# Queries and keys of a small hybrid attention layer, turned by DMA transposes instead of by TensorE

## The chip, the cores and the metric

The kernel runs on one core of one Trainium2 chip. The metric is the device time of one execution in microseconds (us); lower is better.

## What is computed

One layer with 256 positions of width 1024: an attention mixer of three branches, each with its own keys and values, and a SwiGLU feed-forward part, all in float32. Cut to the lines that matter here:

```python
(q_n, k_c, v_c, k_s, v_s, k_w, v_w, g_n, q_m, k_m, v_m, q_x,
 gate_nsa, gate_moba, gate_mem) = split_columns(h @ w_in)
# k_c, v_c: compressed blocks; k_s: selected; k_w: window; q_m, k_m: MoBA; q_x: memory queries
logits = jnp.einsum('bghtd,bgcd->bghtc', q, kc).astype(jnp.float32) * SCALE + bias      # compressed keys
logits = jnp.einsum('bghnqd,bgnkd->bghnqk', qb, kb).astype(jnp.float32) * SCALE + bias[:, :, None]
logits = jnp.einsum('bhqd,bhkd->bhqk', qc, k_own).astype(jnp.float32) * SCALE + bias    # MoBA, own block
logits = jnp.einsum('bhtd,bhmd->bhtm', q, mk).astype(jnp.float32) * SCALE               # memory
```

Each logit is a sum over the 64 channels of a head, so TensorE wants queries and keys with channels on the partitions. The projections leave them with positions on the partitions, and each must be turned.

## The kernel before, in words

The large products are float32 made of two float32r parts. For each 256 weight rows by up to 512 columns (a *sub*, numbered v), SP loads 1 MB *units* of two subs into `raw` (`plain`, line 364 of the helper `unit`), ScalarE rounds them into `wh` (`hi_to`, L532), VectorE takes the remainder into `wl` (`lo_to`, L836), and TensorE runs twelve matmuls (`sub`, L1221 to L1223). A load into one of the four slots of `raw` waits until VectorE has made the low parts of the unit that was there (`free_slot`, on `lo_done`). A block is four subs: blocks 0 to 3 and 5 (B_TAIL) are the attention columns of w_in, 4 (B_MEMKV) the keys and values of the memory, and the gates follow.

After each block ScalarE writes its first 128 rows into `pat` (memory: `kvm`), and VectorE the others; `ev[0]` and `ev[1]` count this. TensorE turns 128x128 tiles by its transpose against `ident` (`qk_batch`, L1334). There are eight batches of four such tiles. Batch 0 are the compressed keys and values; its result is read from PSUM directly. The other seven are pairs of queries or of keys: ScalarE copies each from PSUM to `qt` or `kt` (`evac_qk`, L619). TensorE does them between subs: batches 0, 1, 2 in block 2, batch 3 in block 3, 4 and 5 in block 4, 6 in block 5, and 7 (memory queries) after the first gate sub.

Then the scores of the compressed keys (`compressed_scores`, L1376), then a loop of 24 jobs n, one head each: `scores` (L1413, for two jobs at even n), bias and maximum on VectorE (L1052, L1060, L1062), exponentials on ScalarE (L707), the reciprocal on VectorE (L1075 or L1072), the factor on GpSimd (L489, `p_done`), the transpose of the probabilities on TensorE (`turn`, L1427, one n later), its copy on ScalarE (L685), and `values` (L1464) each fourth job. Between them TensorE does one gate sub for each n. MoBA jobs are n 0 to 3, memory 4 to 7, then the NSA branches.

Every engine runs its instructions in program order. SP's order of DMAs is written out by hand: all weight loads are its, and in the feed-forward part also eleven DMA transposes (`cross`, L434) of 16-bit planes. There GpSimd takes the float32 activations apart into a plane of low and one of high halves (L505, `planes`), SP's DMA turns both (into `crossed`), and GpSimd joins the halves (L510, two copies, into `at`). GpSimd's program in the attention part is short: a memset of `vcz` (L475), two copies for the bias of the compressed scores once `tb` is loaded (L480), a memset of `pcz` (L484), and then L489 for each job.

Of the kernel before, what the change touches and what calls it, by code (L numbers as in the profile page):

```python
# [27 lines left out]
U16 = mybir.dt.uint16  # L28
# [4 lines left out]
P = 128  # L33
# [111 lines left out]
def build_layer(nc, a, out, g_scratch):  # L145
# [13 lines left out]
    with ExitStack() as ctx:  # L159
        def sb(name, shape, dt=F32, stack=ctx):  # L160
            return stack.enter_context(nc.sbuf_tensor(name, shape, dt))
# [43 lines left out]
        with ExitStack() as s:  # L205
# [34 lines left out]
            gsig = sb("gsig", [P, TILES, 3 * NSA_H], F32, s)  # L240
            jst = sb("jst", [P, 5, JOBS, TILES], F32, s)
        with late:
# [42 lines left out]

        qk_pe, qk_ev = sem("qk_pe"), [sem("qk_ev0"), sem("qk_ev1")]

# [37 lines left out]

        def turned_pairs(beta):

            kind, first = QK_BATCHES[beta]
            return (qt if kind == "q" else kt)[:, first:first + 2, :]

        def qk_bank(beta):

            bank = ob[:] if beta == QK_LAST else sbank[:, beta % 2]
            return bank.rearrange("p (a n) -> p a n", a=2)

# [18 lines left out]
        def _(sp):  # L354
# [43 lines left out]
            sp.wait_ge(g_stored, 16)  # L398
            sp.dma_start(tb[:], bass.AP(g_scratch.tensor, 0, [[1, P], [G_W, BIAS_H], [1, SEQ]])).then_inc(tb_d, 16)
            projection(B_TAIL)  # L400
            u = 2 * B_GATE
            for gate_blocks, weights in (((2, 3, 4, 5), (w_moba, w_mem)), ((0, 1), ())):
                for b in gate_blocks:
                    for half in range(2):
                        plain(u, w_in, 4 * half, C_GATES + SLICE * b)
                        u += 1
                for w in weights:
                    unit(u, u % RAW, [(raw[:, u % RAW, 2 * n:2 * n + 2, :], w[:, :, SLICE * n:SLICE * n + SLICE])
                                      for n in range(2)])
                    u += 1  # L410
# [47 lines left out]
        def _(pool):  # L458
# [60 lines left out]
        def _(act):  # L519
# [95 lines left out]

            def evac_qk(beta):

                act.wait_ge(qk_pe, beta + 1)
                nc.scalar.activation(turned_pairs(beta), qk_bank(beta), ACT.Copy).then_inc(qk_ev[beta % 2], 1)  # L619

            evac_cols(0)
# [11 lines left out]
            hi_to(11)  # L633
            act.wait_ge(qk_pe, QK_COMPRESS + 1)
            compress_input(0)
            hi_to(12)
            evac_qk(1)
            hi_to(13)
            evac_qk(2)
            evac_cols(2)  # L640
# [4 lines left out]
            hi_to(16)  # L645
            evac_qk(3)
            for k in range(4, KD):
                mem_hi(k)
            evac_cols(3)
            hi_to(19)  # L650
            evac_qk(4)
            act.wait_ge(memd, 16)
# [4 lines left out]
            nc.scalar.preload_act_table(ACT.Tanh)  # L657
            evac_qk(5)
            act.wait_ge(ev[0], B_ATT + 3)
# [6 lines left out]
            hi_to(24)  # L666
            evac_qk(6)
            evac_cols(5)
# [25 lines left out]
            for n in range(JOBS + 2):  # L694
# [4 lines left out]
                if n < JOBS:  # L699
# [10 lines left out]
                    ins.then_inc(e_done, 1)  # L710
                if n == 0:
                    evac_qk(QK_LAST)
                if 1 <= n <= JOBS:
# [116 lines left out]
        def _(dve):  # L830
# [103 lines left out]
            def compress_input_v():  # L934

                bank = compress_bank(1)
                dve.wait_ge(qk_pe, QK_COMPRESS + 1)
                for g in range(GROUPS):
                    for jj in range(2):
# [3 lines left out]
                                                            [src.ap[0], [2, PAIRS], [CMP_STRIDE, NCMP]]))  # L943
                ins.then_inc(qk_ev[0], 1)

# [271 lines left out]
        def _(pe):  # L1217
# [101 lines left out]

            def qk_batch(beta, blocks_ready, sources):  # L1320
                for t in range(TILES):
                    pe.wait_ge(ev[t], blocks_ready)
                if beta >= 2:
                    pe.wait_ge(qk_ev[beta % 2], beta // 2)
                if beta == 0:
                    pe.wait_ge(constd, 16)
                if beta == 2:
                    pe.wait_ge(cmp_g, 1)
                if beta == QK_LAST:
                    pe.wait_ge(cmp_dve, 5)  # L1330
                for i, src in enumerate(sources):
                    dst = compress_bank(i) if beta == QK_COMPRESS else qk_bank(beta)[:, i]
                    for t in range(TILES):
                        ins = nc.tensor.transpose(dst[:, P * t:P * t + P], src(t), ident)  # L1334
                ins.then_inc(qk_pe, 1)

            def col(c):
                c = pat_col(c)
                return lambda t: pat[:, t, c:c + P]

            def compress_1():

                pe.wait_ge(cmp_pos, 2)
                pe.wait_ge(cmp_g, 1)
                pe.wait_ge(qk_ev[0], 1)
                pe.wait_ge(cmpd, 5 * 16)
# [35 lines left out]
            for w in (512, 512, 256):  # L1382
# [3 lines left out]
            whole_block(1, 4, 4, xh, xl)  # L1386
            whole_block(2, 8, 4, xh, xl, after={0: [lambda: qk_batch(0, 2, [col(C_KC), col(C_VC)])],
                                                1: [lambda: qk_batch(1, 1, [col(C_Q), col(C_Q + P)])],
                                                2: [lambda: qk_batch(2, 1, [col(C_Q + 2 * P), col(C_Q + 3 * P)])]})
            whole_block(3, 12, 4, xh, xl, after={1: [lambda: qk_batch(3, 3, [col(C_KS), col(C_KW)])]})  # L1390
            whole_block(B_MEMKV, 16, 4, memh, meml, ready=mem_ready,
                        after={0: [lambda: qk_batch(4, 4, [col(C_QM), col(C_QM + P)])],
                               1: [lambda: qk_batch(5, 4, [col(C_KM), col(C_KM + P)])],
                               2: [compress_1],
                               3: [add_column_groups]})
            whole_block(B_TAIL, 20, 4, xh, xl, w=ATT_TAIL,
                        after={1: [lambda: qk_batch(6, 5, [lambda t: kvm[:, t, 0:P], lambda t: kvm[:, t, P:2 * P]]), compress_2],
                               3: [compressed_scores]})
# [45 lines left out]
            def values(g):  # L1444

                if g == 0:
                    pe.wait_ge(qk_ev[1], 4)
                else:
                    pe.wait_ge(ol_done, g)
# [25 lines left out]
            for n in range(JOBS + 2):  # L1475
# [14 lines left out]
                else:  # L1490
                    gate_sub(n)
                if n == 0:
                    qk_batch(QK_LAST, 6, [col(C_QX), col(C_QX + P)])
                if 1 <= n <= JOBS:
# [141 lines left out]
```

## Time and profile before

| | |
|---|---|
| median of 3 runs | 411.39 us (411.33 to 411.42) |
| the profiled execution | 411.44 us |
| its span on the core | 409.6 us |
| TensorE matmul busy | 401.7 us (98%) |
| VectorE, ScalarE, GpSimd busy | 264.7, 233.7 and 69.8 us |
| data moved by DMA | 81.71 MB, mean 199 GB/s |
| granted TensorE clock | 0.999 |

The times in the rows below are from the start of the span. The profiled execution is 1.8 us longer than its span. An instruction's line can be that of a helper.

### The profile page before, as it was taken

The numbers are of one execution on the slowest core, as the hardware profiler recorded it, in microseconds if no ns is written. First come the engines' busy times: TensorE is split into PE (matmuls) and PEld (weight loads), VectorE is DVE, ScalarE is ACT, GpSimd is POOL, SyncE is SP. The second block draws the span as 40 slices with busy tenths as digits, with TensorE's granted clock in tenths as the row PEclk, the third lists the DMA queues.
The fourth block names the chain that finished last, engine by engine and source line by source line (L and its number), as shares of the span: only waits on it lengthen the run. The fifth ranks groups of instructions, "written<-read, shape, count | busy, mean of one in ns | idle before, by whom it ended". The sixth has DMA issues, their size and how long they took to land.

```text
span 409.6 us, 5700 instructions
## 1 busy us (share of the span) xinstructions
PE 401.7 (98%) x2026; PEld 324.1 (79%) x2026; DVE 264.7 (65%) x454; ACT 233.7 (57%) x402; POOL 69.8 (17%) x105
## 2 busy tenths in 40 slices
PE   7999999999999999999999999999999999999994
PEld 4788888877777777778888888888888888888883
DVE  2864964886767679945876874466556665655434
ACT  4763973579758667555376863545554456445422
POOL 3030030022112211220000013233322222310000
PEclk9999999999999999999999999999999999999999
DMA  8999993536535332358464569387877777765002
GB/s 287 393 342 358 382 368 115 206 102 213 199 102 180 131 104 102 115 197 321 140 206 153 205 205 258 108 228 230 230 215 205 199 207 224 223 214 205 0 2 103
DMA packets 64017, 81.71 MB, mean 199 GB/s; under 512 B 13692, under 2 KB 40872, under 8 KB 63992
## 3 DMA queue, kind: packets, MB, share of 16 engines
q1 hardware_dynamic: 62088, 76.41, 58.3%
q0 software_dynamic: 1344, 4.43, 3.3%
q10 hardware_dynamic: 560, 0.56, 0.4%
q8 instruction: 14, 0.23, 0.2%
q14 instruction: 11, 0.09, 0.1%
HBM read 77.43 MB, written 1.07 MB: 192 GB/s over the span
## 4 chain that ended last, share of the span: by engine, by line
PE 96%; DMA 2%; ACT 0%; DVE 0%; ACTq 0%; DVEq 0%; issue 0%
PE acc L1221 27%; PE acc L1223 27%; PE acc L1222 27%; PE ob L1464 3%; PE sbank L1413 3%; PE ptb L1427 2%; DMA gx<-in_gx 2%; PE acc L1535 1%; PE acc L1536 1%; PE acc L1541 1%; PE acc L1262 1%; PE acc L1266 1%; PE sbank L1334 1%; PE acc L1267 1%; PE ob L1350 0%; PE ob L1376 0%
## 5 line engine op out<-in xcount | busy, mean ns | idle before, releaser
L836 DVE TENSOR_TENSOR wl<-raw,wh 128x1024 fp32r<-128x1024 f32 (+1 forms) x126 | 156.8, 1254 | 89.7 <-ACT wh L532 89.3
L532 ACT ACTIVATE wh<-raw 128x1024 fp32r<-128x1024 f32 (+1 forms) x126 | 130.3, 1046 | 75.8 <-PE acc L1223 67.7
L1221 PE MATMUL acc<-wh,xlh 128*128 128x512 f32 (+1 forms) x352 | 138.5, 394 | 0.0
L1223 PE MATMUL acc<-wh,xlh 128*128 128x512 f32 (+1 forms) x352 | 135.8, 386 | 0.0
L1222 PE MATMUL acc<-wl,xlh 128*128 128x512 f32 (+1 forms) x352 | 135.6, 385 | 0.0
L1221 PEld LDWEIGHTS acc<-wh,xlh 128*128 128x128 f32 x352 | 66.1, 188 | 15.5 <-issue 3.2
L1223 PEld LDWEIGHTS acc<-wh,xlh 128*128 128x128 f32 x352 | 66.1, 188 | 13.5
L1222 PEld LDWEIGHTS acc<-wl,xlh 128*128 128x128 f32 x352 | 66.2, 188 | 12.3
L510 POOL COPY at<-crossed 128x512 uint16<-128x512 uint16 x22 | 23.7, 1124 | 81.0 <-DMA crossed<-planes 81.0
L489 POOL TENSOR_SCALAR sx<-sx,jst 128x256 f32<-128x256 f32 (+1 forms) x48 | 20.4, 437 | 94.5 <-DVE jst L1072 52.6
L1221 PE MATMUL acc<-wh,ah 128*128 128x512 f32 x88 | 34.2, 389 | 0.0
L1222 PE MATMUL acc<-wl,ah 128*128 128x512 f32 x88 | 34.2, 389 | 0.0
L1223 PE MATMUL acc<-wh,al 128*128 128x512 f32 x88 | 34.2, 389 | 0.0
L707 ACT ACTIVATE sx<-sx,jst 128x128 f32<-128x128 f32 (+1 forms) x40 | 17.9, 450 | 8.1 <-DVE jst L1062 8.1
L785 ACT ACTIVATE glu<-acc,rstd 128x256 f32<-128x256 f32 x22 | 10.4, 475 | 16.0 <-PE acc L1223 16.0
L1222 PEld LDWEIGHTS acc<-wl,ah 128*128 128x128 f32 x88 | 16.5, 188 | 3.5
L1223 PEld LDWEIGHTS acc<-wh,al 128*128 128x128 f32 x88 | 16.5, 188 | 3.5
L1221 PEld LDWEIGHTS acc<-wh,ah 128*128 128x128 f32 x88 | 16.5, 188 | 3.4
L505 POOL COPY planes<-glu 128x1024 uint16<-128x1024 uint16 x11 | 13.5, 1223 | 17.2 <-DVE glu L1170 17.2
L1052 DVE TENSOR_TENSOR sx<-sbank,tb 128x128 f32<-128x128 f32 (+1 forms) x40 | 12.4, 352 | 5.2 <-PE sbank L1413 4.3
L685 ACT ACTIVATE pts<-ptb 128x512 f32<-128x512 f32 x16 | 9.6, 599 | 8.4 <-PE ptb L1427 8.3
L1221 PE MATMUL acc<-wh,oh 128*128 128x512 f32 x32 | 13.0, 405 | 0.0
(196 smaller groups left out, 431.5 us busy)
## 6 DMA issues: line engine op xcount, KB each, us to landing
raw<-in_w_in SPq DMA_DIRECT2D x18, 1024.0 KB
raw<-in_w_ffn_gate SPq DMA_DIRECT2D x22, 512.0 KB
raw<-in_w_ffn_up SPq DMA_DIRECT2D x22, 512.0 KB
raw<-in_w_ffn_down SPq DMA_DIRECT2D x22, 512.0 KB
raw<-in_w_mix_out SPq DMA_DIRECT2D x4, 1024.0 KB
raw<-in_w_mem_kv SPq DMA_DIRECT2D x2, 1024.0 KB
raw<-in_w_nsa_o SPq DMA_DIRECT2D x2, 1024.0 KB
raw<-in_w_in SPq DMA_DIRECT2D x3, 512.0 KB, 8.2
```

What stands on the lines that cost most here:

```text
L489: ins = nc.gpsimd.tensor_scalar(sx[:, n % 2, lo:hi], sx[:, n % 2, lo:hi], jst[:, 4, n, t:t + 1], 1.0, ALU.mult, ALU.mult)
L505: nc.gpsimd.tensor_copy(planes[:], act_tok.bitcast(U16).rearrange("p t (n h) -> p h t n", h=2)).then_inc(planes_done, 1)
L510: ins = nc.gpsimd.tensor_copy(at[:, j].bitcast(U16).rearrange("p f (t n h) -> p h t f n", t=TILES, h=2)[:, h], crossed[:, h])
L532: nc.scalar.activation(wh[:, k, :, 0:w], raw_part(slot, part)[:, :, 0:w], ACT.Copy).then_inc(hi_done, 1)
L707: ins = nc.scalar.activation(sx[:, n % 2, lo:hic], src[:, n % 2, lo:hic], ACT.Exp, bias=jst[:, 1, n, t:t + 1], scale=SCALE, accum_out=jst[ ...
L836: nc.vector.tensor_tensor(wl[:, k, :, 0:w], raw_part(slot, part)[:, :, 0:w], wh[:, k, :, 0:w].bitcast(F32), ALU.subtract).then_inc(lo_done, 1)
L1052: nc.vector.tensor_tensor(sx[:, n % 2, c0:c1], sbank[:, n % 2, c0:c1], tb[:, bh, c1 - c0 - 1::-1], ALU.add).then_inc(dve_c, 1)
L1221: nc.tensor.matmul(bank[:, 0:w], h[:, k, c], wh[:, slot, s, 0:w], start=first, stop=False)
L1222: nc.tensor.matmul(bank[:, 0:w], h[:, k, c], wl[:, slot, s, 0:w], start=False, stop=False)
L1223: return nc.tensor.matmul(bank[:, 0:w], l[:, k, c], wh[:, slot, s, 0:w], start=False, stop=last)
L1413: ins = nc.tensor.matmul(sbank[:, side, c0:c1], qt[half_rows(side), q, P * t:P * t + P], kt[half_rows(side), k, 0:c1 - c0], start=True, st ...
L1464: ins = nc.tensor.matmul(ob[half_rows(side), c0:c1], v, p, start=(i == 0), stop=(i == count - 1))
```

## The change

The seven batches of queries and keys leave TensorE, and their copies leave ScalarE; the compressed keys and values stay (`compress_turn`). In their place, for each pair k from 0 to 6: GpSimd splits the float32 values into two 16-bit planes (`split_qk`), SP turns them by a DMA transpose (`cross_qk`), and GpSimd joins the halves into `qt` or `kt` (`join_qk`, two copies). Two buffers of planes and two of turned planes are used in turn. SP's seven transposes stand between its weight loads, two before block B_TAIL and the others after units 12, 14, 15 and 16. TensorE waits on `qk_joined`: for 2 pairs before the compressed scores, for 5 before `scores(0)` and for all 7 before `scores(4)`. The sixth and the seventh join stand before the job loop of GpSimd and at its n = 2.

```diff
+QK_PAIRS = [("q", Q_NSA), ("q", Q_NSA + 2), ("k", K_SEL), ("q", Q_MOBA), ("k", K_MOBA), ("k", K_MEM), ("q", Q_MEM)]
+QK_READY = [1, 1, 3, 4, 4, 5, 6]
+QK_NSA_Q, QK_NSA_MOBA, QK_ALL = 2, 5, 7
@@ SP
+            def cross_qk(k):
+                sp.wait_ge(qk_split, k + 1)
+                sp.dma_start_transpose(qk_crossed[k % 2].rearrange("p (b n) -> p b n", n=P),
+                                       qk_planes[k % 2]).then_inc(qk_turned[k % 2], 16)
             sp.dma_start(tb[:], ...).then_inc(tb_d, 16)
+            cross_qk(0)
+            cross_qk(1)
             projection(B_TAIL)
             u = 2 * B_GATE
                         plain(u, w_in, 4 * half, C_GATES + SLICE * b)
+                        if u in (12, 14):
+                            cross_qk(2 if u == 12 else 3)
+                        if u in (14, 15, 16):
+                            cross_qk(u - 10)
                         u += 1
@@ GpSimd
-            pool.wait_ge(qk_pe, QK_COMPRESS + 1)
+            def split_qk(k):
+                for t in range(TILES):
+                    pool.wait_ge(ev[t], QK_READY[k])
+                planes_out = qk_planes[k % 2].rearrange("p (h t n) -> p h t n", h=2, t=TILES)
+                sources = qk_sources(k)
+                for t, src in enumerate(sources):
+                    dst = planes_out if len(sources) == 1 else planes_out[:, :, t].rearrange("p h (a n) -> p h a n", a=2)
+                    ins = nc.gpsimd.tensor_copy(dst, src)
+                ins.then_inc(qk_split, 1)
+            def join_qk(k):
+                pool.wait_ge(qk_turned[k % 2], 16 * (k // 2 + 1))
+                for h in range(2):
+                    ins = nc.gpsimd.tensor_copy(turned_pairs(k).bitcast(U16).rearrange("p a (t n h) -> p h t a n", t=TILES, h=2)[:, h],
+                                                qk_crossed[k % 2].rearrange("p (h t a n) -> p h t a n", h=2, t=TILES, a=2)[:, h])
+                ins.then_inc(qk_joined, 1)
+            split_qk(0)
+            split_qk(1)
+            pool.wait_ge(cmp_in_done, 1)
             nc.gpsimd.memset(vcz, 0.0).then_inc(zeroed, 1)
+            join_qk(0)
+            join_qk(1)
+            split_qk(2)
             pool.wait_ge(tb_d, 16)
             (the two copies into tbc)
-            pool.wait_ge(qk_pe, QK_LAST - 1)
+            join_qk(2)
+            split_qk(3)
+            split_qk(4)
+            pool.wait_ge(qk_split, 5)
             nc.gpsimd.memset(pcz, 0.0).then_inc(zeroed, 1)
+            join_qk(3)
+            join_qk(4)
+            split_qk(5)
+            split_qk(6)
+            join_qk(5)
             for n, (kind, *_r) in enumerate(jobs):
+                if n == 2:
+                    join_qk(6)
@@ ScalarE
-            evac_qk(1) ... evac_qk(QK_LAST)
@@ TensorE
-            whole_block(2, 8, 4, xh, xl, after={0: [lambda: qk_batch(0, ...)], 1: [lambda: qk_batch(1, ...)], 2: [lambda: qk_batch(2, ...)]})
+            whole_block(2, 8, 4, xh, xl, after={0: [compress_turn]})
             (and so in blocks 3, 4 and 5)
                 pe.wait_ge(cmp_dve, 4)
+                pe.wait_ge(qk_joined, QK_NSA_Q)
                 if n == 0:
-                    pe.wait_ge(qk_ev[1], 3)
-                    pe.wait_ge(qk_ev[0], 4)
+                    pe.wait_ge(qk_joined, QK_NSA_MOBA)
+                if n == MOBA_H:
+                    pe.wait_ge(qk_joined, QK_ALL)
-                if n == 0:
-                    qk_batch(QK_LAST, 6, [col(C_QX), col(C_QX + P)])
```

## Rows read from the trace of the kernel before

**Rows 1.** The page: busy time and share of each engine, and the chain by engine.
```profile
PE 401.7 (98%) x2026; PEld 324.1 (79%) x2026; DVE 264.7 (65%) x454; ACT 233.7 (57%) x402; POOL 69.8 (17%) x105
...
PE 96%; DMA 2%; ACT 0%; DVE 0%; ACTq 0%; DVEq 0%; issue 0%
```

**Rows 2.** Windows: stretch and its length, busy us (instructions) by engine, clock, DMA share, GB/s.
```profile
50.00:60.00 10.00, 10.00 (x49) 8.23 (x48) 7.46 (x11) 7.08 (x13) 2.65 (x2) 1.00 1.08 373
60.00:70.00 10.00, 10.00 (x111) 8.54 (x110) 3.88 (x11) 3.80 (x8) 0.53 (x1) 1.00 0.48 165
70.00:80.00 10.00, 10.00 (x94) 9.24 (x93) 9.04 (x25) 5.33 (x8) 0.00 (x0) 1.00 0.60 210
```

**Rows 3.** Timeline of TensorE around one batch: start us, us, engine line operation.
```profile
35.74 0.39 PE L1222 MATMUL acc<-wl,xlh 128*128 128x512 f32 x1
35.96 0.39 PE L1223 MATMUL acc<-wh,xlh 128*128 128x512 f32 x1
36.19 0.60 PE L1334 MATMUL sbank<-const,pat 128*128 128x128 f32 x4
36.55 0.48 PE L1221 MATMUL acc<-wh,xlh 128*128 128x512 f32 x1
36.87 0.39 PE L1222 MATMUL acc<-wl,xlh 128*128 128x512 f32 x1
```

**Rows 4.** VectorE's timeline at the first sub of block 3.
```profile
40.80 1.23 DVE L836 TENSOR_TENSOR wl<-raw,wh 128x1024 fp32r<-128x1024 f32 x1 [5.52 <-ACT wh L532]
```

**Rows 5.** SP's timeline: start of each issue, and time until the queue took it.
```profile
37.69 3.70 SPq L399 DMA_DIRECT2D tb<-g_scratch  x1
43.63 12.82 SPq L364 DMA_DIRECT2D raw<-in_w_in  x4
...
63.19 0.39 SPq L364 DMA_DIRECT2D raw<-in_w_in  x1
```

**Rows 6.** GpSimd's timeline, with its idle time and releaser in brackets.
```profile
54.87 2.65 POOL L480 COPY tbc<-tb 128x56 f32<-128x56 f32 x2 [20.70 <-DMA tb<-g_scratch]
81.71 0.84 POOL L489 TENSOR_SCALAR sx<-sx,jst 128x128 f32<-128x128 f32 x2 [20.66 <-DVE jst L1075]
```

**Rows 7.** TensorE's timeline: last compressed score, scores(0), turn(0) with scores(2).
```profile
77.37 0.26 PE L1376 MATMUL ptb<-ckeys,qt 64*128 64x15 f32 x1
77.47 0.91 PE L1413 MATMUL sbank<-kt,qt 64*128 64x128 f32 x8
...
84.36 0.49 PE L1427 MATMUL ptb<-const,sx 128*128 128x128 f32 x3
```

**Rows 8.** The tile view of crossed, whole kernel: durations min/median/max in ns; landing in us.
```profile
L510 POOL COPY at<-crossed x22: 761/776/1751, 248.7 to 360.7; 128x512 uint16<-128x512 uint16 x22
L434 SPq DMA_TRANSPOSE crossed<-planes x11: 1237/1246/1862, 243.2 to 353.7; - x11
...
DMA to landing us min/median/max: 3.9/5.5/5.8
```

**Rows 9.** The tile view of planes, whole kernel: durations min/median/max in ns.
```profile
L505 POOL COPY planes<-glu x11: 1034/1043/2106, 241.2 to 350.6; 128x1024 uint16<-128x1024 uint16 x11
```

**Rows 10.** Windows holding two transposes (issued 331.85, 342.72) with a 1 MB unit each.
```profile
331.00:338.00 7.00, 7.00 (x32) 5.79 (x32) 4.57 (x6) 3.64 (x5) 0.42 (x1) 1.00 0.79 197
342.00:348.00 6.00, 6.00 (x28) 4.99 (x27) 3.46 (x5) 4.84 (x6) 0.00 (x0) 1.00 0.81 218
345.00:346.00 1.00, 1.00 (x7) 0.81 (x5) 0.09 (x1) 0.99 (x2) 0.00 (x0) 1.00 1.00 379
```

**Rows 11.** VectorE's timeline while GpSimd split a block into planes (241.18 to 243.15 us).
```profile
239.23 1.23 DVE L836 TENSOR_TENSOR wl<-raw,wh 128x1024 fp32r<-128x1024 f32 x1 [1.95 <-ACT wh L532]
241.04 3.19 DVE L836 TENSOR_TENSOR wl<-raw,wh 128x1024 fp32r<-128x1024 f32 x2
```

**Rows 12.** Windows at the end, where TensorE is done.
```profile
403.00:404.00 1.00, 0.96 (x5) 0.46 (x3) 0.07 (x1) 0.00 (x1) 0.00 (x0) 1.00 0.71 266
...
408.00:409.00 1.00, 0.00 (x0) 0.00 (x0) 0.00 (x0) 0.00 (x0) 0.00 (x0) 0.77 0.76 285
```

More of the change, by code:

```diff
@@ L241, in build_layer @@
             jst = sb("jst", [P, 5, JOBS, TILES], F32, s)
+            with ExitStack() as early:
+                front = sb("front", [P, 2, 1024], U16, early)
+            qk_planes = [front[:, 0], pts[:, 2].rearrange("p t q -> p (t q)").bitcast(U16)]
+            qk_crossed = [front[:, 1], pts[:, 3].rearrange("p t q -> p (t q)").bitcast(U16)]
         with late:
@@ L284, in build_layer @@
         tbc_done = sem("tbc_done")
-        qk_pe, qk_ev = sem("qk_pe"), [sem("qk_ev0"), sem("qk_ev1")]
+        cmp_in_done, cmp_v_done = sem("cmp_in_done"), sem("cmp_v_done")
+        qk_split, qk_turned, qk_joined = sem("qk_split"), [sem("qk_turned0"), sem("qk_turned1")], sem("qk_joined")
         cmp_pos, cmp_g, cmp_pe, cmp_dve, cmp_act = sem("cmp_pos"), sem("cmp_g"), sem("cmp_pe"), sem("cmp_dve"), sem("cmp_act")
@@ L324, in prob_cols, with turned_pairs @@
             return (0, 128) if t == 0 else (128, 384)
-        def turned_pairs(beta):
-            kind, first = QK_BATCHES[beta]
+        def turned_pairs(k):
+            kind, first = QK_PAIRS[k]
             return (qt if kind == "q" else kt)[:, first:first + 2, :]
-        def qk_bank(beta):
-            bank = ob[:] if beta == QK_LAST else sbank[:, beta % 2]
-            return bank.rearrange("p (a n) -> p a n", a=2)
         def compress_bank(kv):
@@ L473, in _, with qk_sources @@
             nc.gpsimd.dma_start(w2v[:], a["cmp_w2_v"][0]).then_inc(cmpd, 16)
-            pool.wait_ge(qk_pe, QK_COMPRESS + 1)
+            def qk_sources(k):
+                if k == 2:
+                    c = pat_col(C_KS)
+                    return [pat[:, t, c:c + 4 * P].bitcast(U16).rearrange("p (a n h) -> p h a n", a=2, h=2)[:, :, :, 0:P]
+                            for t in range(TILES)]
+                c = pat_col((C_Q, C_Q + 2 * P, None, C_QM, C_KM, None, C_QX)[k] or 0)
+                src = kvm[:, :, 0:2 * P] if k == 5 else pat[:, :, c:c + 2 * P]
+                return [src.bitcast(U16).rearrange("p t (n h) -> p h t n", h=2)]
+            def split_qk(k):
[16 more added lines that the diff above has]
+            pool.wait_ge(cmp_in_done, 1)
             nc.gpsimd.memset(vcz, 0.0).then_inc(zeroed, 1)
+            join_qk(0)
+            join_qk(1)
+            split_qk(2)
             pool.wait_ge(tb_d, 16)
@@ L633, in _ @@
             hi_to(11)
-            act.wait_ge(qk_pe, QK_COMPRESS + 1)
+            act.wait_ge(cmp_in_done, 1)
             compress_input(0)
-            hi_to(12)
-            evac_qk(1)
             hi_to(13)
-            evac_qk(2)
             evac_cols(2)
@@ L936, in compress_input_v @@
                 bank = compress_bank(1)
-                dve.wait_ge(qk_pe, QK_COMPRESS + 1)
+                dve.wait_ge(cmp_in_done, 1)
                 for g in range(GROUPS):
@@ L943, in compress_input_v @@
                                                             [src.ap[0], [2, PAIRS], [CMP_STRIDE, NCMP]]))
-                ins.then_inc(qk_ev[0], 1)
+                ins.then_inc(cmp_v_done, 1)
             evac_cols(0)
@@ L1318, in mem_ready, with compress_turn @@
                 pe.wait_ge(meml_done, 2 * i + 2)
-            def qk_batch(beta, blocks_ready, sources):
+            def compress_turn():
                 for t in range(TILES):
[L1322 to L1332, printed above, removed]
-                    for t in range(TILES):
[L1334 to L1339, printed above, removed]
+                    pe.wait_ge(ev[t], B_ATT + 2)
+                pe.wait_ge(constd, 16)
+                for kv, c in enumerate((C_KC, C_VC)):
+                    for t in range(TILES):
+                        ins = nc.tensor.transpose(compress_bank(kv)[:, P * t:P * t + P], pat[:, t, pat_col(c):pat_col(c) + P], ident)
+                ins.then_inc(cmp_in_done, 1)
             def compress_1():
@@ L1344, in compress_1 @@
                 pe.wait_ge(cmp_g, 1)
-                pe.wait_ge(qk_ev[0], 1)
+                pe.wait_ge(cmp_v_done, 1)
                 pe.wait_ge(cmpd, 5 * 16)
@@ L1386, in _ @@
             whole_block(1, 4, 4, xh, xl)
[L1387 to L1398, printed above, removed]
+            whole_block(2, 8, 4, xh, xl, after={0: [compress_turn]})
+            whole_block(3, 12, 4, xh, xl)
+            whole_block(B_MEMKV, 16, 4, memh, meml, ready=mem_ready, after={2: [compress_1], 3: [add_column_groups]})
+            whole_block(B_TAIL, 20, 4, xh, xl, w=ATT_TAIL, after={1: [compress_2], 3: [compressed_scores]})
             def scores(n):
                 if n == 0:
-                    pe.wait_ge(qk_ev[1], 3)
-                    pe.wait_ge(qk_ev[0], 4)
+                    pe.wait_ge(qk_joined, QK_NSA_MOBA)
                 elif jobs[n - 1][0] == "mem":
@@ L1446, in values @@
                 if g == 0:
-                    pe.wait_ge(qk_ev[1], 4)
+                    pe.wait_ge(cmp_dve, 5)
                 else:
```

11 lines of the change are left out of this document (removed).

## The prediction, made before the changed kernel was run

> **What bounds the kernel now.** I read the page first: TensorE is busy for 401.7 of 409.6 us, and the chain that ended last is TensorE for 96% of the span, so that no other engine and no DMA holds a stretch of it [rows 1]. Then the windows of the stretch that the change touches: from 50 to 80 us TensorE is busy for 10.00 us of each 10 [rows 2]. A microsecond taken from TensorE's program is therefore a microsecond of the end, as long as what it comes to next is ready earlier too; a wait put into that program costs its full length. The same windows show the transfers: until 60 us the queues are full (share 1.08, 373 GB/s), after that they are half empty (0.48) [rows 2]. GpSimd has almost nothing to do before its first job at 81.71 us [rows 6].
>
> **What the change removes.** One batch is four transposes. On TensorE's timeline a matmul follows the one before it by 0.22 to 0.23 us; from L1223 at 35.96 to the second matmul behind the batch (L1222, 36.87) are 0.91 us, where two spacings would be 0.46: a batch costs 0.45 us [rows 3]. Six of them lie ahead of scores(0), 2.7 us, and the seventh between scores(0) and turn(0): 3.15 us in all. The seven copies on ScalarE and their waits go too; TensorE waited for none of them [rows 2], so they are worth nothing by themselves. Part of the gain stops at once at block 3: its first low part is made at 40.80 + 1.23 = 42.03 us, behind a load [rows 4], while TensorE takes it up at 42.5 us; earlier by two batches (0.9 us) it waits 0.4 us there. TensorE would so come to scores(0) at 77.47 - 2.7 + 0.4 = 75.2 us [rows 7]. The tests below decide whether it can go on.
>
> **What it adds: a chain through three queues.** The prices are from the feed-forward part, which turns tiles of the same 128x1024 16-bit size. A split takes 1.04 us (median) [rows 9], a join two copies of 0.76 to 0.78 us, 1.5 us [rows 8], a transpose 3.9 to 5.5 us from its issue to its landing, of which SP is held 1.24 us [rows 8]. For the time that a transpose fills the 16 DMA engines I use two windows with one transpose and one 1 MB unit each: 7 x 0.79 = 5.5 and 6 x 0.81 = 4.9 us of share; the unit takes 1049 KB / 379 GB/s = 2.8 us, which leaves 2.1 to 2.7 us; I take 2.5 [rows 10].
>
> Transposes 0 and 1. SP issues them behind `tb`, at 41.4 us [rows 5]. The queue is served in order as far as the rows show: `tb` issued at 37.69 lands at 54.87, when GpSimd's copies begin [rows 5, 6]. So the two land at about 57.4 and 59.9 us, not at 46. Units 10 to 12 behind them come 5 us later; TensorE needs the first of them after 65 us, so that costs nothing.
>
> From there GpSimd's own order and SP's rule, each waiting for the other: join 1 ends at 61.4; split 2, two half-size copies (an estimate, 1.2 us by [rows 9]), ends at 62.6; the transpose 2 is issued then, SP having waited for it behind unit 12, with units 11 and 12 still in the queue, and lands after 3.9 us at best, 5.5 by the median: 66.5 to 68.1; the copies for the compressed scores (2.65 us [rows 6]) fit in that wait. Join 2 ends at 68.0 to 69.6, split 3 at 69.1 to 70.6, split 4 a microsecond later. Transpose 3 lands 3.9 to 5.5 us after its issue (SP reaches it after unit 14, free since 63.19 us [rows 5]), 73.0 to 76.1, transpose 4 2.5 us behind it at 75.5 to 78.6, and join 4 ends at 77.0 to 80.1. By the lower value of a transpose's work (2.1 us, three times) the lower end is 76. Since units 12, 13 and 14 are queued ahead of these transposes as they were in the feed-forward part, I take the rows' medians rather than the minimum, but not in full: 78.6. There scores(0) waits for five joins: it starts at 78.6 in place of 75.2, and 1.1 us later than before.
>
> The second wait. GpSimd then splits pair 5 (1.04), splits pair 6, and waits in join 5 for a transpose that can't be issued before split 5: 3.9 to 5.5 us, then 1.5 us for the join. Only then comes its first job, whose input is ready 81.71 - 77.47 = 4.2 us after scores(0), and which takes 0.84 us [rows 6, 7]: it ends 1.04 + 3.9 to 5.5 + 1.5 + 0.84 = 7.3 to 8.9 us after join 4. TensorE needs it at turn(0), 84.36 - 77.47 = 6.89 us after scores(0), now 6.45 without the seventh batch [rows 7]. A second stall of 0.85 to 2.4 us. So turn(0) starts at 78.6 + 8.1 = 86.7 us in place of 84.36: 2.3 us later. The 3.15 us that TensorE saved are used up in that; nothing of them is left to count again.
>
> After it: join 6 stands before job 2. Its transpose is issued about 3 us after join 4 and lands by 8.5, join 5 and jobs 0 and 1 of GpSimd end after 9; the join's 1.5 us end at about 11, and job 2's factors are wanted 11 us and more after scores(0): hidden. Units 13 to 17 are held on SP behind the transposes, by up to 8 us; they are wanted 10 us and more after they would land. From turn(1) on I expect the old order, shifted.
>
> VectorE and GpSimd: while GpSimd split a block, two low-part instructions took 3.19 us where one alone takes 1.23 [rows 11], so about 0.75 us is lost in a collision. Between 60 and 70 us VectorE is busy for 3.9 us of 10 [rows 2], and its low parts stand ahead of TensorE by more than that; I cost it at 0, at most 0.75 us, as cover is thin only at 70 to 80 us. The Trainium skill (SBUF — State Buffer, "SBUF: two separate sides") calls the pair of ports that the two share an exclusive lock, not a division of bandwidth. By that rule a join could wait for a whole 1.2 us instruction; the longest join copy, 1.75 us in place of 0.78 [rows 8], agrees. With one such collision on the chain the time would be 1 us more.
>
> **The sum.** 411.44 (the profiled execution, 0.05 above the median of the runs shown) - 3.15 + 0.4 (block 3) + 3.4 (scores(0)) + 1.65 (turn(0)) = 413.7 us. With the lower bounds: join 4 at 76, turn(0) at 83.3 but TensorE arrives at 82.5: 1.05 us ahead of before, 410.4. With the upper: join 4 at 80.1, 8.9 more and a join of 2.4 in place of 1.5: turn(0) at 89.9, 5.5 later, 417.
>
> **Rivals.** (a) The chain ends in time, and the change is faster. It does so if the transposes aren't served behind the queue, 0 and 1 landing 5.5 us after their issue, before 50 us: all else then comes 8 to 10 us earlier, join 4 before 71 and join 5 before 80, and only the 0.4 us at block 3 is left: 411.4 - 3.15 + 0.4 = 408.7 us. For it: the slots between 60 and 75 us have a share of 0.5 to 0.6 [rows 2]. Against it: `tb`'s 17 us from issue to landing [rows 5, 6]. (b) The two stalls are short, near the lower bounds, and eat only what was saved: 410.5 to 412.2 us. (c) The stall costs clock as well. The granted clock is 1.00 (2.4 GHz) in every window up to 408; in the last one, 4 us after TensorE's last matmul, it is 0.77, so it fell from the higher of its two levels (2.4 GHz) towards the lower (1.2) [rows 12]. The stall at scores(0) might do the same; one gate sub of twelve matmuls at 0.227 us (2.7 us) at half speed adds 2.7 us: 416.4. The Trainium skill (TensorE: Matmul & The Clock Gate, "Why this matters for your kernels") warns of idle gaps in TensorE between bursts as what sends it back to the lower level; the row at the end agrees.
>
> **Chances.** The forecast, slower by two stalls (412.3 to 415.5 us): 0.55. (c): 0.06. The upper bounds: 0.05. (b): 0.17, of which 0.04 is faster by over 0.2%. (a): 0.17. A measurement of this kernel can tell 0.2%, 0.8 us, from no change. Faster by over 0.2%: 0.21; within it: 0.13; slower: 0.66. The range that leaves out no more than 2 in 10 takes the upper bounds in and reaches below to the short stalls: 410.0 to 416.5 us; it leaves out (a). The likeliest case alone has 412.3 to 415.5.
>
> **What would show it.** TensorE's share in the window of 70 to 80 us falls below 10.00, with an idle time before the first L1413 that is put down to GpSimd's join, 3.4 us, and one before the first L1427, 0.85 to 2.4 us, released by L489; the first two transposes land just after `tb`; GpSimd's fifth join ends near 78.6 us and its first L489 near 86. The prediction is wrong if join 1 ends before 55 us, if TensorE has no idle time between 40 and 90 us, or if the joins take much more or less than 1.5 us.

## The result, and the profile after

| | before | after |
|---|---|---|
| median | 411.40 us | 414.22 us (413.41 to 414.51, 4 runs) |
| a later series of the changed kernel | 411.58 us (14 runs) | 413.00 us (412.54 to 413.25, 5 runs) |
| profiled execution, span | 411.44, 409.6 us | 414.51, 412.7 us |

The ratio is 1.006 (95% interval 1.0038 to 1.0082) in the first series and 1.0034 (1.0021 to 1.0048) in the second: slower, by 1.4 to 2.8 us. The page of after has TensorE as long at work as before, and no longer alone on the chain; the lines answer to [rows 1]:

```profile
PE 401.9 (97%) x1998; PEld 323.4 (78%) x1998; DVE 267.3 (65%) x454; ACT 230.2 (56%) x395; POOL 86.2 (21%) x127
...
PE 80%; DMA 8%; SPq 4%; POOL 3%; DVE 2%; issue 2%; ACT 1%; DVEq 0%; POOLq 0%; ACTq 0%
```

TensorE ran 28 transposes less and is busy for the same time: something slowed the rest. The windows of after show what. The same windows of the kernel before have 10.00 us and a clock of 1.00 each (70 to 80 us is in [rows 2]):

```profile
40.00:50.00 10.00, 8.44 (x38) 6.67 (x37) 7.22 (x10) 7.56 (x11) 0.00 (x0) 1.00 1.05 388
...
70.00:80.00 10.00, 8.65 (x79) 7.52 (x78) 8.95 (x22) 4.73 (x8) 6.63 (x6) 0.87 0.79 173
80.00:90.00 10.00, 10.00 (x41) 7.67 (x42) 4.89 (x18) 5.15 (x12) 5.69 (x9) 0.79 0.95 264
```

TensorE's timeline has three places to look at: block 3, scores(0) and turn(0). An idle time and its releaser stand in brackets, and turn(0) has none (the last two places answer to [rows 7]):

```profile
43.22 0.47 PE L1265 MATMUL acc<-wh,xlh 128*128 128x512 f32 x1 [1.56 <-DVE wl L880]
...
78.14 1.65 PE L1440 MATMUL sbank<-kt,qt 64*128 64x128 f32 x8 [1.23 <-POOL kt L513]
...
80.31 0.63 PE L1266 MATMUL acc<-wl,xlh 128*128 128x512 f32 x1
80.74 0.63 PE L1267 MATMUL acc<-wh,xlh 128*128 128x512 f32 x1
...
87.42 0.49 PE L1454 MATMUL ptb<-const,sx 128*128 128x128 f32 x3
```

Scores(0) starts at 78.14 instead of 77.47 us, 0.67 later although six batches are gone. From there to turn(0) TensorE has no idle time and takes 9.28 us; before it took 6.89 with the seventh batch, so 6.45 without. A matmul follows the last by 0.43 us instead of 0.23. One-microsecond windows of after give the reason:

```profile
76.00:77.00 1.00, 0.91 (x18) 0.81 (x16) 1.00 (x1) 0.00 (x0) 1.00 (x2) 1.00 0.81 313
77.00:78.00 1.00, 0.00 (x0) 0.00 (x0) 0.97 (x3) 0.00 (x0) 1.00 (x1) 0.71 0.01 2
78.00:79.00 1.00, 0.86 (x6) 0.86 (x8) 0.93 (x5) 0.00 (x0) 1.00 (x3) 0.50 0.00 0
...
83.00:84.00 1.00, 1.00 (x4) 0.81 (x3) 0.97 (x4) 0.47 (x3) 0.95 (x2) 0.50 1.02 336
84.00:85.00 1.00, 1.00 (x5) 0.77 (x5) 0.87 (x2) 0.67 (x4) 1.00 (x1) 0.88 0.99 346
```

The granted clock fell from 1.00 (2.4 GHz) to 0.50 (1.2 GHz) within the wait for the fifth join and stayed there for some 7 us. That is 9.28 - 6.45 = 2.8 us. The waits of this profile (1.56 at block 3, 0.4 ahead of `compress_2`, told below, and 1.23 us) are 3.2 us in all and use up the 3.15 us that were saved, so that what is left is about the clock's part: turn(0) is 3.06 us later than before, the span 3.1. It doesn't follow that the kernel would be as fast as before with the clock at 1.00; e1 tries that.

GpSimd's and SP's timelines of after, the chain in between:

```profile
56.59 2.54 POOL L513 COPY qt<-front 128x512 uint16<-128x512 uint16 x2 [22.56 <-DMA front<-front]
59.06 1.43 POOL L513 COPY qt<-pts 128x512 uint16<-128x512 uint16 x2
...
65.60 1.44 POOL L513 COPY kt<-front 128x512 uint16<-128x512 uint16 x2 [2.97 <-DMA front<-front]
...
73.37 1.44 POOL L513 COPY qt<-pts 128x512 uint16<-128x512 uint16 x2 [3.81 <-DMA pts<-pts]
74.72 3.36 POOL L513 COPY kt<-front 128x512 uint16<-128x512 uint16 x2
...
82.18 1.44 POOL L513 COPY kt<-pts 128x512 uint16<-128x512 uint16 x2 [1.98 <-DMA pts<-pts]
```

```profile
42.49 10.39 SPq L389 DMA_TRANSPOSE front<-front  x1
52.93 2.51 SPq L389 DMA_TRANSPOSE pts<-pts  x1
```

Join 4 is the one with 3.36 us, where a join alone takes 1.44. VectorE's two low parts beside it took 3.05 us (one alone takes 1.2):

```profile
74.42 3.05 DVE L880 TENSOR_TENSOR wl<-raw,wh 128x1024 fp32r<-128x1024 f32 x2
```

Two low parts take 2.35 us by themselves and the join 1.44, 3.8 us one after the other; here both were done in 3.66 us (74.42 to 78.08). At 1.44 us the join would have ended at 76.2, before TensorE came (its last compressed score starts at 76.65).

### The profile page after: what moved, and what is told of

The parts are those of the page before. It is cut to its first block, busy times and chain, and to the rows that moved or that the text cites. A ratio compares the mean times of both kernels' runs of the same rounds, so it can differ in the third digit from the quotient of the medians.

```text
span 412.7 us, 5665 instructions
## 1 busy us (share of the span) xinstructions
PE 401.9 (97%) x1998; PEld 323.4 (78%) x1998; DVE 267.3 (65%) x454; ACT 230.2 (56%) x395; POOL 86.2 (21%) x127
## 4 chain that ended last, share of the span: by engine, by line
PE 80%; DMA 8%; SPq 4%; POOL 3%; DVE 2%; issue 2%; ACT 1%; DVEq 0%; POOLq 0%; ACTq 0%
PE acc L1265 23%; PE acc L1266 23%; PE acc L1267 23%; DMA x<-in_x 4%; DMA front<-front 3%; PE sbank L1440 3%; PE ob L1491 3%; PE ptb L1454 2%; SPq L365 1%; DMA pts<-pts 1%; DVE wl L880 1%; SPq L403 1%; POOL kt L513 1%; POOL qt L513 1%; SPq L406 1%
## 5 line engine op out<-in xcount | busy, mean ns | idle before, releaser
L880 DVE TENSOR_TENSOR wl<-raw,wh 128x1024 fp32r<-128x1024 f32 (+1 forms) x126 | 159.6, 1278 | 92.1 <-ACT wh L590 91.6
L568 POOL COPY at<-crossed 128x512 uint16<-128x512 uint16 x22 | 22.2, 1051 | 82.3 <-DMA crossed<-planes 82.3
L563 POOL COPY planes<-glu 128x1024 uint16<-128x1024 uint16 x11 | 12.3, 1122 | 18.4 <-DVE glu L1214 18.4
L1440 PE MATMUL sbank<-kt,qt 64*128 64x256 f32 (+1 forms) x96 | 12.3, 376 | 1.2 <-POOL kt L513 1.2
```

The lines of the kernel that those rows point to most:

```text
L563: nc.gpsimd.tensor_copy(planes[:], act_tok.bitcast(U16).rearrange("p t (n h) -> p h t n", h=2)).then_inc(planes_done, 1)
L568: ins = nc.gpsimd.tensor_copy(at[:, j].bitcast(U16).rearrange("p f (t n h) -> p h t f n", t=TILES, h=2)[:, h], crossed[:, h])
L880: nc.vector.tensor_tensor(wl[:, k, :, 0:w], raw_part(slot, part)[:, :, 0:w], wh[:, k, :, 0:w].bitcast(F32), ALU.subtract).then_inc(lo_done, 1)
L1440: ins = nc.tensor.matmul(sbank[:, side, c0:c1], qt[half_rows(side), q, P * t:P * t + P], kt[half_rows(side), k, 0:c1 - c0], start=True, st ...
```

## The experiments

Ten runs. The first two are on the clock, the next three on the chain and on block 3, the rest on what the change could give.

**e1: TensorE kept at work in the wait before scores(0).**

```diff
                 if n == 0:
+                    for t in range(TILES):
+                        pe.wait_ge(ev[t], B_MEMKV + 1)
+                    for _ in range(2):
+                        nc.tensor.matmul(acc[:, 0, 0], still[:, 0:P], still[:, 0:512], start=True, stop=True)
                     pe.wait_ge(qk_joined, QK_NSA_MOBA)
```

> The changed kernel, with two matmuls of 512 columns (float32, result never read) put into TensorE's wait ahead of scores(0), some 1.7 us of work in a wait of 1.2 us. Theory (the stall costs its own 1.2 us, and the fall of the granted clock to 0.50 from 77 to 84 us another 2.8 us): the clock stays at 1.00, the first gate sub takes 2.7 us instead of 4.9, and the time is 411.4 to 412.2 us, about 2.5 us below the changed kernel's 414.2. If turn(0) then waits for GpSimd's first factor, that is seen as a new idle time of up to 0.5 us. Rival (the clock falls whatever TensorE does there, because of the many small matmuls of the compressed scores or of the wait at block 3): the clock is still 0.50 behind scores(0), 414 us or more.

412.96 us (412.42 to 413.93), ratio 1.0044 (1.0031 to 1.0058). In its profile the clock is 1.00 in every window from 70 to 100 us, scores(0) starts at 78.04 and turn(0) at 84.79, with a new short wait:

```profile
78.04 0.93 PE L1444 MATMUL sbank<-kt,qt 64*128 64x128 f32 x8
...
84.79 0.55 PE L1458 MATMUL ptb<-const,sx 128*128 128x128 f32 x3 [0.16 <-POOL sx L547]
```

From scores(0) to turn(0) are 6.75 us in place of 9.28, with the idle time at the very place not filled by anything useful. The clock's part at this place is thus shown. The time misses the expected 411.4 to 412.2 us: it is only 1.3 us lower than in the first series and level with the second, and still 1.5 us above the kernel before. The fill ends 0.7 us after the fifth join (77.37 us), and the wait behind it came to light: turn(0) waits 0.16 us for GpSimd's first factor. In this profile turn(0) is 0.43 us later than before but the span 1.0 us longer, so another 0.6 us are lost behind it, in which I found only waits of 0.2 us. This kernel alone wouldn't settle the size.

**e7: the same wait put into the kernel before.**

```diff
+            pool.wait_ge(cmp_pe, 4)
+            nc.gpsimd.memset(pts[:, 0:3], 0.0).then_inc(idled, 1)
...
                 if n == 0:
+                    pe.wait_ge(idled, 1)
```

> The kernel before with one idle time of about 1.5 us put ahead of scores(0): TensorE waits there for a memset that GpSimd starts when the compressed scores are done. Nothing else is changed. Theory (the fall of the clock in the changed kernel comes from the idle time at that place, behind the small matmuls): the granted clock falls to 0.50 for some 6 to 7 us here too, and the time is 411.4 + 1.5 + 2.8 = 415.7 us, at least 415. Rival (it needs the low activity of the whole stretch before as well, or is chance): clock 1.00 and 412.9 us.

415.21 us (414.62 to 415.73), ratio 1.0088 (1.0073 to 1.0104). Its profile:

```profile
78.96 1.65 PE L1417 MATMUL sbank<-kt,qt 64*128 64x128 f32 x8 [1.50 <-POOL pts L487]
88.48 0.49 PE L1431 MATMUL ptb<-const,sx 128*128 128x128 f32 x3
```

```profile
78.00:79.00 1.00, 0.04 (x2) 0.04 (x2) 0.89 (x3) 0.01 (x1) 0.91 (x1) 0.50 1.04 406
...
81.00:82.00 1.00, 1.00 (x4) 0.71 (x4) 0.97 (x4) 0.00 (x0) 0.00 (x0) 0.50 0.00 0
84.00:85.00 1.00, 1.00 (x4) 0.75 (x4) 0.96 (x3) 0.00 (x0) 0.17 (x1) 0.71 0.00 0
```

One idle time of 1.5 us, in a kernel without any transpose by DMA, costs 3.9 us: 1.5 for itself, and 9.52 instead of 6.89 us between scores(0) and turn(0). The theory stands, and the rival, that the changed kernel's whole stretch before is needed, falls. It doesn't follow that every wait of this length lowers the clock: TensorE's 1.56 us at block 3, behind matmuls of 512 columns, left it at 1.00 (the window of 40 to 50 us of after), and so did 1.74 us at the same place in e8.

**e2: transposes 0 and 1 ahead of tb.**

```diff
+            cross_qk(0)
+            cross_qk(1)
             sp.dma_start(tb[:], ...).then_inc(tb_d, 16)
-            cross_qk(0)
-            cross_qk(1)
```

> The changed kernel with the first two transposes issued ahead of the load of tb (1.5 MB) instead of behind it. Theory (the queue is served in order and everything in GpSimd's chain hangs on the landing of transpose 1): they land 4 us or more earlier, at about 52 and 54 us in place of 56.5; join 4 ends near 73 us in place of 78.1, before TensorE comes to scores(0) at 76.7; no stall there, clock 1.00 throughout, and what is left of the saving is 3.15 us less the wait at block 3 (1.7 us): 409.5 to 410.5 us. Rival (the chain is bound by the waits for evacuated blocks and by SP's order behind units 12 to 14, not by tb): join 4 stays within 1 us of 78 us, and the time at 413.5 to 414.5.

414.52 us (414.00 to 415.09), ratio 1.0076 (1.0063 to 1.0090): the rival. Transpose 0 landed 4.4 us earlier, as expected, and nothing came of it; join 4 ended at 78.16 us, and scores(0) waited 1.88 us:

```profile
52.18 5.34 POOL L513 COPY qt<-front 128x512 uint16<-128x512 uint16 x2 [18.57 <-DMA front<-front]
57.44 1.43 POOL L513 COPY qt<-pts 128x512 uint16<-128x512 uint16 x2
...
65.64 1.44 POOL L513 COPY kt<-front 128x512 uint16<-128x512 uint16 x2 [5.12 <-DMA front<-front]
...
75.78 2.38 POOL L513 COPY kt<-front 128x512 uint16<-128x512 uint16 x2
```

Join 0 fell into a stretch in which VectorE works without a pause and took 5.34 us instead of 1.44; transpose 2 was issued 1.6 us earlier and landed at the same 65.6 us, behind the loads. Not the landing of the first two sets the end of join 4, but what follows them; joins 3 and 4, 2.4 us each, collided as well.

**e3: splits 0 and 1 held back.** In the first profile unit 6 landed at 40.76 us, 1.05 later than before, and a low part at 24 us had been slow beside split 0. I took the one for the cause of the other.

```diff
+            pool.wait_ge(lo_done, 12)
             split_qk(0)
             split_qk(1)
```

> The changed kernel with splits 0 and 1 of GpSimd held back until VectorE has made low part v = 7, some 4 us later. Theory (these splits collide with VectorE's low part at 24 us, 1.1 us longer there, which frees the slot of unit 6 1.1 us later, which lands 1.05 us later at 40.8 us): the low part is back at 1.2 us, unit 6 lands at 39.7, TensorE's wait at block 3 falls from 1.6 to about 0.6 us, and tb and the transposes behind it land 1 us earlier; scores(0) still waits about 1.2 us and the clock still falls: 413.1 to 413.5 us. Rival (the later landing of unit 6 is chance in the queue): the wait at block 3 stays 1.6 us, 414.2 us.

413.28 us (412.32 to 414.38), ratio 1.0039 (1.0025 to 1.0053). The time lies in the range that I expected, but the waits don't bear it out: the one at block 3 is 1.13 us, not 0.6, and the one ahead of scores(0) 1.83. This theory fell: held back, the two splits took 1.97 and 2.04 us instead of 1.05, in another collision, and in e1 and in the second profile of the changed kernel, which have the splits where they were, ScalarE takes unit 6 up at 39.99 and 40.11 us, as here (40.02). The later landing in the first profile isn't explained by the splits; it varies.

**e4: no turning at all, the ceiling.** `qt` and `kt` are filled once; splits, transposes and joins are gone.

```diff
+            nc.gpsimd.memset(qt[:], 0.25).then_inc(qk_joined, 4)
+            nc.gpsimd.memset(kt[:], 0.25).then_inc(qk_joined, 3)
             (every split_qk, cross_qk and join_qk taken out)
```

> The changed kernel without the turning of the seven pairs: no splits, transposes or joins, qt and kt filled with a constant by GpSimd, so that part of the computation is left out. It is the ceiling of the change: TensorE's saving without its price. Theory: 3.15 us less than before, of which 0.4 us are lost in a wait at block 3 for a low part behind the load of unit 6: 408.5 to 409.0 us. If the whole saving is had, 408.2; if the batches in block 2 were all cover for that load (0.9 us), 409.2.

409.18 us (409.03 to 409.45), ratio 0.9948 (0.9934 to 0.9962): the last of the three cases in the expectation. 2.25 us less than the 411.43 beside it: five batches of 0.45, not seven. TensorE waits 1.26 us at block 3 here too, without any split or transpose:

```profile
42.39 0.47 PE L1247 MATMUL acc<-wh,xlh 128*128 128x512 f32 x1 [1.26 <-DVE wl L862]
```

**e5 and e6: two pairs by TensorE, five by DMA.** If the two batches in block 2 are covered by the load, they may as well stay; and the MoBA pairs, wanted first, can go first.

```diff
+QK_PAIRS = [("q", Q_MOBA), ("k", K_MOBA), ("k", K_SEL), ("k", K_MEM), ("q", Q_MEM)]
+whole_block(2, 8, 4, xh, xl, after={0: [compress_turn], 1: [lambda: nsa_turn(0)], 2: [lambda: nsa_turn(1)]})
+                        for k in {12: (0, 1), 14: (2, 3), 16: (4,)}.get(u, ()):
+                            cross_qk(k)
@@ GpSimd, in this order
+split 0, split 1, memset pcz, the copies into tbc, join 0, join 1, split 2, split 3, join 2, join 3, split 4
+(join 4 at n = 2)
```

> A third arrangement: the two batches of NSA queries stay on TensorE in block 2 (and their copies on ScalarE), the other five pairs go by GpSimd and DMA, the MoBA pairs first, with their transposes behind unit 12, ahead of units 13 and 14. Theory (work in block 2 is free, because TensorE would wait for the load of unit 6 in its place; a turned pair costs nothing if it is joined before its scores, and each batch taken out behind block 3 is worth 0.45 us): five batches, 2.25 us, no stall at scores(0) and none at turn(0), clock 1.00: 409.0 to 409.5 us, about the 409.2 of the kernel that turns nothing. Rival (GpSimd's copies and SP's held loads cost VectorE and TensorE something wherever they stand): 410 to 411.4 us, with TensorE idle somewhere between 55 and 100 us.

409.67 us (409.48 to 409.80), ratio 0.9957 (0.9943 to 0.9971): faster than both, and the best version found, though 0.2 us above the range expected. Joins 0 and 1 end at 64.5 us, scores(0) starts at 75.81 without a wait, and turn(0) 6.42 us later:

```profile
75.81 0.91 PE L1453 MATMUL sbank<-kt,qt 64*128 64x128 f32 x8
82.23 0.49 PE L1467 MATMUL ptb<-const,sx 128*128 128x128 f32 x3
```

```diff
+            nc.gpsimd.memset(kt[:], 0.25).then_inc(qk_joined, 1)
+            nc.gpsimd.memset(qt[:, Q_MOBA:], 0.25).then_inc(qk_joined, 4)
             (every split_qk, cross_qk and join_qk of e5 taken out)
```

> The arrangement of the mixed kernel without its five splits, transposes and joins; the MoBA and memory queries and all keys are filled with a constant, so that part of the computation is left out. It differs from the kernel that turns nothing in the two batches that TensorE does in block 2. Theory (these two are covered by the wait for unit 6): the same time as without any, 409.2 us within 0.3, with the idle time before the first matmul of block 3 shorter by about 0.9 us. Rival (the batches cost their 0.9 us wherever they are): 410.1 us. The distance of the mixed kernel to this one is the price of five turned pairs.

409.24 us (409.18 to 409.46), ratio 0.9948 (0.9934 to 0.9961), the same as e4, and the idle time at block 3 is shorter by the two batches, 0.41 for 1.26 us:

```profile
42.50 0.47 PE L1259 MATMUL acc<-wh,xlh 128*128 128x512 f32 x1 [0.41 <-DVE wl L874]
```

So the batches of block 2 are free on TensorE, and five pairs turned in time cost 409.67 - 409.24 = 0.4 us in all.

**e8: e1 with join 5 moved to n = 2,** behind GpSimd's first two jobs.

```diff
             split_qk(6)
-            join_qk(5)
             for n, (kind, *_r) in enumerate(jobs):
                 if n == 2:
+                    join_qk(5)
                     join_qk(6)
```

> The changed kernel with the filling matmuls ahead of scores(0), as in the first experiment (412.96 us), and with join 5 moved from ahead of GpSimd's first job to n = 2. It takes the second wait alone away. Theory (GpSimd's first factor is late because join 5 waits for its transpose): the first L547 starts at about 81.5 us instead of 83, turn(0) comes without a wait (0.16 to 0.3 us there before), and the two joins at n = 2 are hidden behind job 2: 412.3 to 412.8 us. Rival (the late factor costs nothing, since the exponentials and reciprocals set it): 413.0 us and the same idle time before turn(0).

412.01 us (411.69 to 412.82), ratio 1.0015 (1.0006 to 1.0024), 0.95 us less than e1. There is no idle time before turn(0) any more, and the two places are 6.42 us apart for the 6.75 of e1: the second wait of the prediction exists, once the clock doesn't hide it, though it is small. The time is a little below the 412.3 to 412.8 us expected.

**e9 and e10: all seven by DMA, MoBA pairs ahead of pair 2; and the changed kernel again.**

```diff
-QK_PAIRS = [NSA q, NSA q, ("k", K_SEL), ("q", Q_MOBA), ("k", K_MOBA), ("k", K_MEM), ("q", Q_MEM)]
+QK_PAIRS = [NSA q, NSA q, ("q", Q_MOBA), ("k", K_MOBA), ("k", K_SEL), ("k", K_MEM), ("q", Q_MEM)]
+                        for k in {12: (2, 3), 14: (4, 5), 16: (6,)}.get(u, ()):
+                            cross_qk(k)
```

> The changed kernel with all seven pairs still turned by DMA, in another order: the MoBA queries and keys (pairs 3 and 4, wanted by scores(0)) ahead of the keys of the selected blocks and of the window (pair 2, wanted by scores(8)). Their transposes stand behind unit 12, the next two behind unit 14, the last behind unit 16; scores(0) waits for four joins, and GpSimd has joins 4 and 5 and split 6 ahead of its first job. Theory (what costs is that the fifth join ends behind TensorE's arrival at scores(0), not the transposes themselves): the fourth join ends near 71 us, TensorE doesn't wait there, the clock stays at 1.00, and the time is that of the mixed kernel, 409.5 to 410.0 us, since the two batches in block 2 are covered either way. Rival (seven turned pairs hold up loads and VectorE, whatever their order): 411 us or more.

410.53 us (410.04 to 411.96), ratio 0.9975 (0.9965 to 0.9984): faster than before by 0.25%, 2.5 us below the changed kernel beside it. The order of the pairs, with the places of the transposes, splits, joins and of the memset of `pcz` that were moved along with it, is what made the change a loss; the single moves weren't tried apart. The fourth join ends at 68.4 us, there is no wait before scores(0), and the clock is 1.00 there. The time is above the 409.5 to 410.0 us expected. Each taken against the kernel before beside it, this kernel gains 1.05 us and e5 1.68, and the two intervals overlap.

Its profile is of its slowest execution (411.96 us) and has a fall of the clock of its own, at a place that no edit touches:

```profile
10.26 0.73 PE L1304 MATMUL acc<-wh,xlh 128*128 128x512 f32 x2 [1.49 <-ACT wh L598]
...
11.00:12.00 1.00, 0.93 (x3) 0.81 (x4) 1.00 (x3) 1.00 (x4) 0.00 (x0) 0.77 1.06 388
12.00:13.00 1.00, 1.00 (x4) 0.72 (x3) 1.00 (x3) 1.00 (x4) 0.00 (x0) 0.50 1.05 387
...
14.00:15.00 1.00, 1.00 (x3) 0.79 (x3) 1.00 (x3) 0.81 (x2) 0.00 (x0) 0.52 1.05 387
15.00:16.00 1.00, 1.00 (x6) 0.80 (x5) 0.92 (x2) 0.29 (x1) 0.00 (x0) 1.00 1.04 383
```

Here the wait of 1.49 us stands behind matmuls of 512 columns; in the kernel before, the wait at this place was 1.20 us and the clock stayed. TensorE comes 1.9 us later to block 1 than before (21.30 for 19.38 us), and so has no wait at block 3, and reaches scores(0) at 77.49 us, where e5 does at 75.81. It also has 0.61 us of idle time before `compress_2` (for VectorE's L1026) and 0.33 before turn(0), which the mixed kernel hasn't. So this profile says little of what sets the median.

> The changed kernel once more, beside the reordered one on the same chip. Expected: 414.2 us within 0.6, and in its trace again a wait of about 1.2 us ahead of scores(0) and the clock at 0.50 behind it. If the wait is shorter in this profile, the join that collides with VectorE's low parts should be shorter too.

413.00 us, below the 414.2 within 0.6 that I expected. The wait is there again, 1.25 us with a join of 3.37, and the clock falls again but comes back sooner; the windows of this profile:

```profile
80.00:81.00 1.00, 1.00 (x4) 0.71 (x4) 0.51 (x3) 0.65 (x4) 0.00 (x0) 0.50 1.10 205
81.00:82.00 1.00, 1.00 (x5) 0.83 (x4) 0.40 (x3) 1.00 (x4) 0.24 (x1) 0.83 0.90 86
82.00:83.00 1.00, 1.00 (x7) 0.80 (x6) 0.97 (x4) 0.52 (x1) 1.00 (x2) 1.00 0.90 303
```

Turn(0) starts at 85.71 us here and at 87.42 in the first profile. From scores(0) to turn(0) are 8.02 us, 1.6 more than 6.45, for 2.8 in the first profile. How long the slow stretch lasts differs between executions of one kernel, and with it the time. The mean clock of the nine executions of the two series goes with their times: 0.990 or 0.991 at 414.18 to 414.51 us, 0.993 or 0.994 at 413.00 to 413.41, and 0.996 at 412.54 and 412.81. The kernel before has 0.995 to 1.000, so even the last two, whose mean clock is that of the kernel before, are 1.0 to 1.2 us slower than its 411.58: that much isn't the clock's.

## Why the prediction was right or wrong

The time (413.7 predicted, 414.22 and 413.00 measured), the sign and the place of the first wait, for join 4 ahead of scores(0), were right. The sum was made of other terms than I gave it: I forecast waits of 0.4, 3.4 and 1.65 us, 5.45 in all; the first profile has waits of 1.56, 0.4 and 1.23 us and 2.8 us of clock, 6.0 in all. That the two come out so near is luck.

- **The saving, 0.45 us a batch:** right where TensorE has no wait behind it. e4 gains 2.25 us, five batches.
- **Block 3, 0.4 us of wait:** mis-sized. The wait was 1.56 and 1.18 us in the two profiles and 1.26 in e4, so the two batches of block 2 (0.9 us) saved next to nothing. I had TensorE come at 41.6 and the low part at 42.03 us; they came at 41.66 and 43.08 us in the first profile, 41.39 and 42.43 in the second. I had taken both times from one profile as if they didn't vary. ScalarE took unit 6 up at 39.8 to 40.8 us in all other profiles, and 39.71, which I used, is the earliest seen. TensorE went on behind its wait near 10 us at 9.92 us in that profile, and at 9.28 to 9.83 in all others but e9's, so it also comes earlier to block 3.
- **The first transposes at 57.4 and 59.9 us:** right in that they landed behind `tb`, before 56.6 and 59.1. But SP wasn't held 1.24 us by each: 10.39 us by the first and 2.51 by the second, at a place where four loads held it for 12.82 before [rows 5], and units 10 to 12 were issued from 55.48 in place of 43.63 us. It cost TensorE nothing: it is busy for 10.00 us in both windows from 50 to 70 us.
- **The chain to join 4, end at 78.6 us:** 78.1, for another reason. Transposes 2 and 4 landed before my lower bounds (join 2 began at 65.60 us for 66.5, join 4 at 74.72 for 75.5) and 3 near its own (73.37 for 73.0), and the time was used up by the collision of join 4 with VectorE's low parts, 1.9 us. I had costed these at nothing in the forecast, with 1 us as a possible extra. The rule that I cited from the Trainium skill (SBUF — State Buffer, "SBUF: two separate sides"), the pair of ports as an exclusive lock, fits it: two copies of 0.72 us ran for 3.36 beside two low parts, and the four instructions took about as long as they would one after the other. By e2's 5.34 us a join may pay more than one such wait.
- **TensorE's arrival at scores(0), 75.2 us:** 76.8. Besides block 3, 0.4 us were lost before `compress_2`: VectorE's small operations ahead of it ran beside split 4 and the memset behind it (67.95 to 69.57 us). Of after, and the same instruction before:

```profile
68.32 0.73 DVE L1020 TENSOR_TENSOR hx<-hx 128x60 f32<-128x60 f32 x1
```

```profile
68.98 0.22 DVE L976 TENSOR_TENSOR hx<-hx 128x60 f32<-128x60 f32 x1
```

- **The stall at scores(0), 3.4 us:** 1.23 us, since TensorE came 1.6 us later and the join ended 0.5 earlier.
- **The stall at turn(0), 1.65 us:** mis-sized, and hidden by the clock. Transpose 5, issued at 79.06 us, let join 5 begin at 82.18, after 3.1 us for the 3.9 to 5.5 that I had. GpSimd's first job began at 83.67 us and took 1.8 us instead of 0.84, beside a low part of VectorE: it ended near 85.5, 7.4 us behind join 4 for the 8.1 forecast. At full clock TensorE would have come to turn(0) at 78.14 + 6.45 = 84.6 us, for a wait of 0.9 us (an estimate from these rows); with the clock at 0.50 it came at 87.42. e1 shows 0.16 us of it, as its scores(0) starts 0.7 us after the join, and e8 takes it away. The 0.95 us between the medians of e1 and e8 are more than that explains.
- **Rival (c), the clock, chance 0.06, price 2.7 us:** this is what happened, for 2.8 us in the first profile and 1.6 in the second. The mechanism and its price were right and the chance too low; its time, 416.4 us, wasn't reached, as the waits were shorter. The Trainium skill (TensorE: Matmul & The Clock Gate, "Why this matters for your kernels") names idle gaps as the danger, and e7 agrees with its clock of 0.50 behind one of 1.5 us. That a gap of this length does so isn't the whole of it: the 1.56 us at block 3 left the clock at 1.00.
- **Rival (a), 408.7 us if the chain ends in time:** the ceiling is 409.2 (e4, e6), and e9, e5 get to 410.5 and 409.7. That the transposes waited behind `tb` wasn't what stood against it (e2); the order of the pairs, with the places that go with it, was (e9).

What stays open: whether e9 is really behind e5, and why; where the rest of the difference between e1 and e8 comes from; and why the clock falls behind one wait and not behind another as long, and how long it stays down.

## What to carry to other kernels

Work moved off the bounding engine is paid back where that engine first waits for it: list the consumers by the time at which each wants its operand, and turn in that order, before counting what was saved. Work that stands ahead of a transfer that is late anyway is free, and taking it away gains nothing. On TensorE an idle time of 1.5 us cost 3.9 us in all through the clock (e7), and one of 1.56 us at another place only itself, so a change that risks one must be priced both ways. And a forecast that comes out right is worth checking term by term.

## What the runs showed of the hardware

- An idle time of 1.5 us behind the small matmuls of the compressed scores (15 columns each) brought the granted clock from 1.00 to 0.50 for about 6 us, for 2.6 us of loss besides itself (e7); with two matmuls of 512 columns in the gap the clock stayed (e1).
- An idle time of 1.49 us behind matmuls of 512 columns brought it from 1.00 to 0.50 as well, for some 3 us (e9, at 11 to 15 us); 1.20 us at the same place (before) and 1.56 and 1.74 us at block 3 (the changed kernel, e8) did not.
- SP was held for 10.39 us by one DMA transpose of 256 KB (issued at 42.49 us) and for 1.24 us by the same at 61.59; the DMA engines' share is 1.03 to 1.05 at both, so the share doesn't tell which it will be. Behind `tb` and the unit loads, the first landed 14.0 us after its issue.
- GpSimd's 16-bit copies of 0.72 us each took up to 2.7 us on the mean beside VectorE's low parts (5.34 us for two, e2), and one of VectorE's small operations, 0.22 us before, took 0.73 beside a split.
